# A decoder block with 32 experts: order of the last experts, and the size of the gate/up loads

**Profile.** The page is one execution under the profiler, slowest core; times in us unless marked ns, Lnnn a source line. Parts: engine busy times, 40 slices in busy tenths (PEclk is TensorE's granted clock), DMA queues, the critical chain, the costliest instruction groups (busy, mean ns, idle before and its releaser), DMA issues.

```text
span 1047.3 us, 12104 instructions
## 1 busy us (share of the span) xinstructions
PE 989.6 (94%) x4742; PEld 390.7 (37%) x4742; DVE 250.7 (24%) x670; ACT 142.0 (14%) x261; POOL 33.2 (3%) x36
## 2 busy tenths in 40 slices
PE   7999999999999999999999999999999999999996
PEld 6878533333333333322233322233333333332332
DVE  6998421211111111111111110111111111111012
ACT  3234311011100100111101100111111110110013
POOL 6060000000000000000000000000000000000000
PEclk9998999999999999999999999999999999999999
DMA  9993699999999999999999999999999999999994
GB/s 247 343 429 118 251 419 424 401 422 429 424 427 425 425 426 427 428 424 427 427 424 427 424 426 427 427 424 424 427 426 429 424 426 426 427 425 424 427 425 190
DMA packets 57188, 419.53 MB, mean 401 GB/s; under 512 B 5580, under 2 KB 22124, under 8 KB 24400
## 3 DMA queue, kind: packets, MB, share of 16 engines
q1 hardware_dynamic: 55888, 418.28, 96.5%
q0 software_dynamic: 688, 0.89, 0.4%
q10 hardware_dynamic: 592, 0.08, 0.1%
HBM read 418.18 MB, written 1.05 MB: 400 GB/s over the span
## 4 chain that ended last, share of the span: by engine, by line
PE 57%; DMA 38%; ACT 2%; issue 1%; SPq 1%; DVE 1%; POOL 0%; ACTq 0%; DVEq 0%
DMA dn_ring<-in_w_down 26%; PE bank L1138 22%; PE bank L1171 15%; DMA gu_ring<-in_w_gate_up 11%; PE bank L981 5%; PE bank L1121 3%; PE bank L1096 3%; PE bank L1002 3%; PE bank L1087 2%; ACT reg L546 1%; PE bank L1159 1%; SPq L305 1%; PE bank L1154 1%; DMA gu_ring<-in_lru_bx 1%; DMA xh<-in_x 0%
## 5 line engine op out<-in xcount | busy, mean ns | idle before, releaser
L1138 PE MATMUL bank<-gu_ring,reg 128*64 128x512 f32 x2048 | 449.8, 595 | 9.5 <-DMA gu_ring<-in_w_gate_up 8.7
L1138 PEld LDWEIGHTS bank<-gu_ring,reg 128*64 128x64 f32 x2048 | 143.6, 137 | 312.7 <-issue 293.4
L1171 PE MATMUL bank<-dn_ring,reg 128*64 128x512 f32 x1024 | 233.4, 598 | 26.5 <-DMA dn_ring<-in_w_down 19.1
L861 DVE TENSOR_SCALAR reg<-bank 128x256 f32<-128x256 f32 x64 | 24.2, 419 | 671.8 <-PE bank L1138 671.8
L1171 PEld LDWEIGHTS bank<-dn_ring,reg 128*64 128x64 f32 x1024 | 69.8, 136 | 169.4 <-issue 119.4
L541 ACT ACTIVATE reg<-reg 128x512 f32<-128x512 f32 x32 | 20.1, 629 | 503.4 <-DVE reg L861 503.4
L1121 PE MATMUL bank<-reg 64*128 64x512 f32 x256 | 63.6, 615 | 0.7 <-ACT reg L548 0.7
L1096 PE MATMUL bank<-xh,reg 128*64 128x512 f32 x264 | 62.3, 593 | 0.0
L981 PE MATMUL bank<-reg,gu_ring 128*128 128x272 f32 (+1 forms) x256 | 58.3, 390 | 0.8 <-DVE reg L635 0.8
L548 ACT ACTIVATE reg<-bank 128x512 f32<-128x512 f32 x32 | 19.1, 597 | 255.0 <-PE bank L1171 255.0
L981 PEld LDWEIGHTS bank<-reg,gu_ring 128*128 128x128 f32 x256 | 48.5, 190 | 10.0 <-issue 0.9
(11 more groups left out here) (223 smaller groups left out, 399.4 us busy)
## 6 DMA issues: line engine op xcount, KB each, us to landing
gu_ring<-in_w_gate_up SPq DMA_DIRECT2D x128, 2048.0 KB, 27.3
dn_ring<-in_w_down SPq DMA_DIRECT2D x128, 1024.0 KB, 20.8
gu_ring<-in_w_in SPq DMA_DIRECT2D x16, 512.0 KB, 8.6
dn_ring<-in_w_out SPq DMA_DIRECT2D x4, 1024.0 KB, 10.9
xh<-in_x SPq DMA_DIRECT2D x2, 512.0 KB, 4.1
out<-gu_ring SPq DMA_DIRECT2D x4, 256.0 KB, 2.4
gu_ring<-in_g_final SPq DMA_DIRECT2D x1, 512.0 KB, 24.4
cst<-in_shape_constants SPq DMA_DIRECT2D x1, 329.5 KB, 14.3
```

Of the source, the lines that this page charges most:

```text
L861: ins = V.tensor_scalar(half(xglu, b), glu_v[:, 0], 7.0, None, ALU.min)
L1138: ins = mm(gub[b][64 * h:64 * h + 64, :], xgT[:, j, :], gu_ring[:, s, j, 1024 * h + 512 * b:1024 * h + 512 * b + 512], start=False, stop=( ...
L1171: ins = mm(db[64 * h:64 * h + 64, :], actT[:, at:at + SLOTS], dn_ring[:, k, 512 * h:512 * h + 512], start=(k == 0), stop=(k == KD - 1))
```

**Timings so far.**

- time, median of 3 runs: 1050.7 us (1047.49 to 1050.81)
- the profiled execution, its own time: 1049.07 us
- its span: 1047.3 us
- TensorE matmuls busy: 989.6 us, 94%
- moved by DMA: 419.53 MB, mean 401 GB/s
- gate/up loads of 2 MB: 128, median 27.3 us from issue to landing
- down loads of 1 MB: 128, median 20.8 us from issue to landing
- TensorE waiting for down weights, from 200 us on: 19.1 us in 38 waits
- TensorE waiting for gate/up weights, from 200 us on: 8.7 us in 9 waits

**Reference program.**

```python
def moe_ffn(u, w_router, b_router, w_gu, b_gu, w_down, b_down):
    ...
    vals, idx = lax.top_k(logits, TOP_K)          # 4 of 32
    wts = jax.nn.softmax(vals, axis=-1)
    gates = jnp.einsum("nk,nke->ne", wts, jax.nn.one_hot(idx, N_EXPERTS, dtype=jnp.float32))
    def expert_step(acc, xs):
        wgu, bgu, wd, bd, g = xs
        hgu = tok @ wgu + bgu                     # 256 x 1024 @ 1024 x 2048
        x_glu = jnp.minimum(hgu[:, 0::2], SWIGLU_LIMIT)
        x_lin = jnp.clip(hgu[:, 1::2], -SWIGLU_LIMIT, SWIGLU_LIMIT)
        act = x_glu * jax.nn.sigmoid(SWIGLU_ALPHA * x_glu) * (x_lin + 1.0)
        out = act @ wd + bd                       # 1024 x 1024
        return acc + g[:, None] * out, None
...
h = h + moe_ffn(rms_norm(h, g_ffn), ...)
h = rms_norm(h, g_final)                          # 256 x 1024 out
```

**Change tried.** Experts 4 to 29 load gate/up in two halves of 4 MB, waited for and released by halves. Experts 2, 3, 30 and 31 keep quarters. Both gate/up loads of 30 and 31 are issued ahead of down 30 and down 31. The final gain is loaded early, to another place. On TensorE gate/up 31 goes ahead of down 30, the gather for a 33rd pass moves into the branch that needs it, and the last combine releases its four banks one by one; ScalarE's last copy of down goes to VectorE, and one of the four output stores to ScalarE's queue.

```diff
-        gfin = gu_ring[:, 1, 0, 0:D]
+        gfin = reg2[:, 0:D]
...
+            def gu_quarters(s, e, free):
+
+                for j in range(GP):
+                    sp.wait_ge(gu_used[s], free[j])
+                    sp.dma_start(gu_slot(s, j), gu_rows(e, j)).then_inc(gu_in[s][j], 16)
+
             def gu_load(s, e, done):
 
-                for j in range(GP):
-                    sp.wait_ge(gu_used[s], done * GP + (j + 1))
-                    sp.dma_start(gu_slot(s, j), gu_rows(e, j)).then_inc(gu_in[s][j], 16)
+                for j in range(2):
+                    sp.wait_ge(gu_used[s], done * 2 + (j + 3))
+                    sp.dma_start(gu_half(s, j), gu_half_rows(e, j)).then_inc(guh_in[s][j], 16)
...
+            sp.wait_ge(back_ps, 4)
+            sp.dma_start(gfin, g_final.partition_broadcast(P)).then_inc(gfin_in, 16)
+
+            for s in (1, 0):
+                gu_quarters(s, 3 - s, (1, 2, 3, 4))
+                dn_load(2 - s, 1 - s)
+            with sp.Fori(2, TURN) as g:
                 gu_load(1, g * 2, g - 1)
                 dn_load(g * 2 - 1, g * 2 - 2)
                 gu_load(0, g * 2 + 1, g - 1)
...
-            gu_load(1, NE - 2, NE // 2 - 2)
+            gu_quarters(1, NE - 2, (NE - 1, NE - 1, NE, NE))
+            gu_quarters(0, NE - 1, (NE - 1, NE - 1, NE, NE))
             dn_load(NE - 2, NE - 3)
-
-            gu_load(0, NE - 1, NE // 2 - 2)
             dn_load(NE - 1, NE - 2)
-
-            sp.wait_ge(gu_used[1], NE // 2 * GP)
-            sp.dma_start(gfin, g_final.partition_broadcast(P)).then_inc(gfin_in, 16)
...
-            for t in range(TT):
-                for b in range(2):
-                    h = slice(512 * b, 512 * b + 512)
-                    if b == 0 and t == 0 or b == 1 and t == 1:
-                        sp.wait_ge(out_act, t + 1)
-                    else:
-                        sp.wait_ge(out_ok, t + 1)
-                    sp.dma_start(out[0, t * P:(t + 1) * P, h], outb[:, t, h]).then_inc(out_done, 16)
+            for t, b in ((0, 1), (0, 0), (1, 0)):
+                h = slice(512 * b, 512 * b + 512)
+                if t == b:
+                    sp.wait_ge(out_act, 1)
+                else:
+                    sp.wait_ge(out_ok, t + 1)
+                sp.dma_start(out[0, t * P:(t + 1) * P, h], outb[:, t, h]).then_inc(out_done, 16)
...
+            sigmoid(NE - 2)
+            gather_copy(NE - 1)
+            gates_copy(NE - 2)
+            act_copy(NE - 2)
+            sigmoid(NE - 1)
+            act.wait_ge(y_ps, NE - 1)
+            nc.scalar.activation(yv, db[:, :], ACT.Copy).then_inc(y_ok, 1)
+            act_copy(NE - 1)
+            gates_copy(NE - 1)
...
+                act.wait_ge(fin_ev, 4)
...
+            act.wait_ge(out_act, 2)
+            act.dma_start(out[0, P:2 * P, 512:1024], outb[:, 1, 512:1024]).then_inc(out_done, 16)
...
+            expert(NE - 2, 1, NE // 2)
+            expert(NE - 1, 0, NE // 2, more=False)
+            v.wait_ge(y_ps, NE)
+            V.tensor_copy(yv, db[:, :]).then_inc(y_ok, 1)
...
-                    if last:
-                        ins.then_inc(bd_ps, 1)
-
-            def expert(n, s, loads, before, between=None, before_turn=None, before_down=None):
+                        if last:
+                            ins.then_inc(bd_ps, 1)
...
+                    if halves and j % 4 == 0:
+                        pe.wait_ge(guh_in[s][j // 4], loads * 16)
+                    if not halves and j % PK == 0:
...
-                    if j % PK == PK - 1:
+                    if j % freed == freed - 1:
                         ins.then_inc(gu_used[s], 1)
...
-                expert(g * 2, 1, g + 1, g * 2 - 1)
-                expert(g * 2 + 1, 0, g + 1, g * 2)
-
-            with pe.Fori(1, NE // 2 - 4) as g:
+                expert(g * 2, 1, g - 1, g * 2 - 1, halves=True)
+                expert(g * 2 + 1, 0, g - 1, g * 2, halves=True)
+
+            expert(2, 1, 2, 1)
+            expert(3, 0, 2, 2)
...
-            expert(NE - 2, 1, NE // 2, NE - 3)
-            expert(NE - 1, 0, NE // 2, NE - 2)
+            expert_up(NE - 2, 1, 3, NE - 3)
+            gate_up(NE - 1, 0, 3, NE - 2)
+            down(NE - 2)
+            act_turned(NE - 1)
+            combine(NE - 2)
+            pe.wait_ge(oh_ok, 2 * NE)
+            gates_turned(NE - 1)
+            pe.wait_ge(y_ok, NE - 1)
+            down(NE - 1)
             n_x = pe.value_load(qi[0:1, XCOLS:XCOLS + 1], min_val=0, max_val=XCOLS - 1)
             with pe.If(n_x > 0):
+                gather(NE, 2 * NE + 1)
+                turn_gathered(NE)
                 with pe.Fori(0, n_x) as q:
-                    expert(q + NE, 0, q + (NE // 2 + 1), q + (NE - 1))
+                    expert(q + NE, 0, q + (NE // 2 - 2), q + (NE - 1), halves=True)
                     pe.wait_ge(y_ok, q + (NE + 1))
+            pe.wait_ge(gT_ok, NE)
             combine(NE - 1, last=True)
```

More of the change, by code:

```diff
@@ L232, in build @@
         gu_in = [[sem(f"gu_in{s}_{j}") for j in range(GP)] for s in range(2)]
+        guh_in = [[sem(f"guh_in{s}_{j}") for j in range(2)] for s in range(2)]
         dn_in = [sem(f"dn_in{j}") for j in range(4)]
@@ L273, in gu_rows, with gu_half, gu_half_rows @@
             return gu_v[e, :, PK * F2 * j:PK * F2 * (j + 1)]
+        def gu_half(s, j):
+            return gu_ring[:, s, 4 * j:4 * j + 4, :].rearrange("p k n -> p (k n)")
+        def gu_half_rows(e, j):
+            return gu_v[e, :, 4 * F2 * j:4 * F2 * (j + 1)]
         def dn_slot(j):
@@ L343, in _ @@
             second_load(1)
-            with sp.Fori(1, TURN) as g:
+            sp.wait_ge(back_ps, 4)
[4 more added lines that the diff above has]
+            with sp.Fori(2, TURN) as g:
                 gu_load(1, g * 2, g - 1)
@@ L550, in _, with sigmoid, gates_copy, act_copy @@
             expert(0)
-            with act.Fori(1, NE) as n:
+            with act.Fori(1, NE - 2) as n:
                 expert(n)
+            def sigmoid(n):
+                act.wait_ge(glu_ok, n + 1)
+                nc.scalar.activation(sigm, xglu, ACT.Sigmoid, scale=1.702).then_inc(sg_ok, 1)
+            def gates_copy(n):
+                act.wait_ge(gT_ps, n + 1)
+                nc.scalar.activation(gT, gub[1][:, 0:SEQ], ACT.Copy).then_inc(gT_ok, 1)
+            def act_copy(n):
+                act.wait_ge(aT_ps, n + 1)
+                nc.scalar.activation(actT, gub[0][:, :], ACT.Copy).then_inc(aT_ok, 1)
+            sigmoid(NE - 2)
[7 more added lines that the diff above has]
+            gates_copy(NE - 1)
             act.wait_ge(q_ok, 1)
@@ L555, in _ @@
             with act.If(n_x > 0):
+                gather_copy(NE)
                 with act.Fori(0, n_x) as q:
@@ L577, in _ @@
             square(0, 1)
-            act.wait_ge(bd_ps, 2)
+            act.wait_ge(bd_ps, 3)
             square(1, 0)
@@ L843, in _, with expert @@
             base = step[0] + 1
-            def expert(n, s, use, between=None):
-                one_hot(n + 1)
+            def expert(n, s, use, between=None, more=True):
+                if more:
+                    one_hot(n + 1)
                 for t in range(TT):
@@ L852, in expert @@
                     between()
-                v.wait_ge(gu_used[s], use * GP)
+                v.wait_ge(gu_used[s], use * 2 + 2)
                 def half(a, b):
@@ L872, in expert @@
                 V.tensor_tensor(actv, lin, sigm, ALU.mult).then_inc(act_ok, 1)
-                select(n + 1)
-                gathered(n + 1)
+                if more:
+                    select(n + 1)
+                    gathered(n + 1)
             expert(0, 1, 1, between=list_places)
@@ L891, in _ @@
             v.wait_ge(q_ok, 1)
-            with v.Fori(1, NE // 2) as g:
+            with v.Fori(1, NE // 2 - 1) as g:
                 expert(g * 2, 1, g + 1)
                 expert(g * 2 + 1, 0, g + 1)
+            expert(NE - 2, 1, NE // 2)
+            expert(NE - 1, 0, NE // 2, more=False)
+            v.wait_ge(y_ps, NE)
+            V.tensor_copy(yv, db[:, :]).then_inc(y_ok, 1)
             v.wait_ge(q_ok, 1)
@@ L897, in _ @@
             with v.If(n_x > 0):
+                one_hot(NE)
+                select(NE)
+                gathered(NE)
                 with v.Fori(0, n_x) as q:
@@ L919, in scaled @@
                 V.tensor_scalar(outb[:, t, h], outb[:, t, h], rstd3[:, t:t + 1], None, ALU.mult).then_inc(out_ok, 1)
-            v.wait_ge(bd_ps, 1)
+            v.wait_ge(bd_ps, 2)
             gained(0, 1)
@@ L925, in _ @@
             sum_sq(0)
-            v.wait_ge(bd_ps, 2)
+            v.wait_ge(bd_ps, 4)
             gained(1, 1)
@@ L1122, in combine, with gate_up @@
                                  start=False, stop=True, skip_group_check=True)
-                    if last:
-                        ins.then_inc(bd_ps, 1)
-            def expert(n, s, loads, before, between=None, before_turn=None, before_down=None):
+                        if last:
```

(39 more changed lines are left out.)

**Outcome.** Run time stayed within half a per cent, down by 0.32%.

| | before | changed |
|---|---|---|
| time, median | 1050.33 us (7 runs, 1047.49 to 1050.91) | 1046.24 us (7 runs, 1042.67 to 1047.58) |
| ratio | 1 | 0.9968, 95% interval 0.9955 to 0.9981 |
| the profiled execution, its own time | 1049.07 us | 1046.5 us |
| its span | 1047.3 us | 1044.7 us |

The ratio is 3.4 us of 1050 (the medians lie 4.1 us apart). The time is inside the range that was given, but 3.4 us are less than half of the 7.1 us forecast.

The account below looks back on a forecast made before the run. From 180 us on the transfers were taken to bound the kernel. Load rate -3.6, end of down 31 -2.1, norm -1.1 and store -0.3 summed to -7.1 us, giving 1043.6 us, range 1040.3 to 1048.0.

Parts of the forecast that it names:

- the 3.5 us forecast for it: Reordered end: down 31 ending 2.1 us earlier, norm squares 1.1 us earlier, and a store from ScalarE's queue saving 0.3 us.
- The rate of the stream: Gate/up loads of 26 experts: two fewer loads each at 0.07 us fixed cost, 3.6 us less transfer time.
- slots are free long before the stream reaches them, so nothing starves: Gate/up loads in halves: later waits and releases would not idle the stream; no loss was put down for it.
- The forecast's own case for a slower kernel: 4 MB loads no faster, stream idle some 7 us around the turn and before down 31: about 1054 us; slower 0.05.
- The order of the last experts: Last experts: down 31 follows gate/up 31, down 30 and combine 30, ending at about 1034.7 instead of 1036.8 us, -2.1 us.
- only moved: Load of the final gain, 1.2 us: it only moves ahead, so down 31's last quarter still lands at about 1032 us.
- The norm: After the last combine: ScalarE's table load comes earlier and squares start at the first bank, -1.1 us.
- the fourth store: Output at the end: a store issued from ScalarE's queue saves about 0.3 us.
- the quarters of 30 and 31 absorb: Last experts: TensorE trails the stream by up to 3.5 us more with halves, and quarters of 30 and 31 absorb that.

**Why 7.1 us were forecast and 3.4 us came.**

Times from t0 are counted here from the start of expert 0's gate/up matmuls, as the part ahead of it varied by 3.7 us between profiles.

The main cause of the outcome: the reordered end alone is worth what was measured, and the 4 MB loads give back at two places what they save in 26 experts. With the end alone and every gate/up load left at 2 MB, the kernel took 1044.49 us, 0.9958 of the kernel before; the whole change took 1046.24 us, 0.9968. The halves alone came to 0.9986. Between the profiles of the first two, the larger loads save 26 x 0.15 = 3.9 us; the first load of expert 4 goes out 3.4 us later (68.14 against 64.76 us from t0), because it waits for half a slot; and behind the last weights of expert 29 the changed kernel needs 1.3 us more. That leaves it 0.8 us behind at the end, as measured (918.13 against 917.32 us from t0). That the time lies in the stated range is in part luck: the end brought about 1 us more than the 3.5 us forecast for it, while the loads brought nothing.

- **The rate of the stream was right.** The forecast took 0.07 us off for each load saved, two per expert. The period of an expert, up to expert 20, fell from 29.53 to 29.38 us. The Trainium skill (DMA: Bandwidth & Descriptors, Bandwidth) has larger single transfers nearer the peak, 341 GB/s at 1 MB and 425 GB/s at 16 MB, issued from GpSimd; in this queue of loads from SyncE the trace agrees in direction, with 426 and then 428 GB/s in 400 to 660 us.

- **The step that failed: "slots are free long before the stream reaches them, so nothing starves".** That was read off the experts from 900 us on, where loads wait in a long queue, and taken for all. At expert 2 the queue is empty: in 190 to 195 us the stream ran at 293 GB/s even before, waiting for TensorE to release a quarter. With the first half of the slot to wait for, the first load of expert 4 went out 8.68 us after expert 2's matmuls began instead of 4.96 us, and the stream fell to 77 GB/s. By the bytes missing in 190 to 200 us this cost 3.4 us, by the time of that load from t0 3.0 us. The slice of 401 GB/s among slices of 419 and more, in the profile of the kernel before, was visible beforehand and was passed over. The forecast's own case for a slower kernel had the stream idle behind coarser releases, but placed that around expert 20 and before down 31. With experts 4 and 5 back in quarters the stretch has its 297 GB/s again, and the profile, counted from the first gate/up matmul, ends 3.3 and 3.2 us earlier in two profiles; timed on the same chip the kernel took 1044.45 us against 1046.32 us, with intervals of the ratios that still overlap. With the wait made longer by half a slot the kernel took 1053.17 us against the same 1046.32 us, clear of the noise. By the Trainium skill (DMA: Bandwidth & Descriptors, Anatomy of one DMA) a wait on a semaphore is held by the issuing sequencer, and DMA engines only consume what is queued; the trace agrees, in the changed kernel SyncE's next issue is at 194.71 us and the stream comes back right behind it, 77 GB/s in 190 to 195 us and 347 in the 5 us after.

- **TensorE hid it in the usual views.** Between 200 and 396 us TensorE waits for no weights in the changed kernel, and it is busy 95% of the span. The loss comes out at the next place where the stream leads: at down 19 the changed kernel, which has saved 2.4 us by 16 experts of 0.15 us, stands 0.6 us behind the one before.

- **The order of the last experts was undersized.** Forecast for it: down 31 ends 2.1 us earlier, held by the landing of its own last quarter. With the end alone, at 2 MB loads, the last combine starts 4.05 us earlier from t0, and down 31 waits for none of its weights. What counts is the work behind the last wait: 16.57 us behind gate/up 31 before, 12.89 us behind down 30 with the new order, 3.7 us less; the other 0.4 us are earlier weights. The 0.5 MB of the final gain, 1.2 us at 426 GB/s, were put down as only moved, with the last quarter still landing at the same time. They now cross in 120 to 130 us, where the stream had stood at 121 GB/s (215 in the changed kernel), and no longer stand in the last loads. With rate and gap on top the last combine of the changed kernel starts 3.3 us earlier, where the forecast had 5.7 us (3.6 and 2.1).

- **The norm was oversized.** The forecast had 1.1 us for squares that start at the first bank and 0.3 us for the fourth store. From the last combine's start to the end, 9.79 us became 9.38 us, 0.4 us less instead of 1.4. The squares did start earlier, 1.12 us after the combine instead of 1.84, but the second root still stands behind the first scaling on ScalarE: it comes 4.92 us after the combine's start, before 5.13 us.

- **The other step that failed: "the quarters of 30 and 31 absorb" TensorE's lag.** They absorb it only in part. The last half of expert 29 leaves 7.09 us of matmuls behind its landing, a quarter 3.65 us. From the wait for expert 29's last weights to the last combine it took 73.16 and 72.95 us in two profiles of the changed kernel, and 73.29 and 73.06 us with experts 4 and 5 in quarters, but 71.90 us with the new end and 2 MB loads throughout: 1.1 to 1.4 us more with halves. With experts 4 and 5 in quarters those weights of expert 29 came 3.9 us earlier (from t0) than with 2 MB loads, but gate/up 31, ahead of which TensorE waited for no further weights, started only 2.75 us earlier: 1.1 us are TensorE's lag. The last quarter of down 30 was awaited only 2.6 us earlier as well, so the stream had lost some time too; why, no run shows.

**What to carry to other kernels.**

A larger load saves a fixed cost per load, and it also waits for and releases a larger piece of its buffer. Before merging loads, do not go by the average rate of the stream, but look for its thinnest place. Here the slice where GB/s dipped was one where each load went out the moment its piece of the buffer came free, and there the size of the released piece set the stream. Keep small pieces at such a place and merge elsewhere. And where profiles of two kernels are compared for 3 us in 1000, count from a common event behind the parts that vary.

**What the hardware showed beyond that.**

- A stop of the stream of 3 to 5 us at 195 us arrived almost whole 500 us later although TensorE waited for no weights for 200 us in between: 5.4 us later at the issue, 5.25 us later at down 19.
- TensorE's granted clock fell for a short while at varying places: to a mean of 0.71 in 185 to 190 us (before) and 0.66 there (changed), with none there in two of the eight profiles. In the changed kernel it stood at 0.50, the lower of its two levels, from 933 to 936 us. What came just ahead of the falls near 933 us (changed) and 965 us (the kernel with the longer wait) were waits of 1.97 and 1.96 us for a half of the weights; 32 matmuls then took 8.78 instead of 7.09 us. Not every such wait was followed by one (1.93 us at 903 us, with 7.09 us behind it). A fall in expert 2 delays the release of its slot, and so the stream.
- Loads of 1 MB and 2 MB one behind the other in a full queue cost about 0.07 us each beyond their bytes: an estimate from 4.90 us between two landings of 2 MB and 2.48 us between two of 1 MB. The period of an expert bears it out, 0.15 us less with two loads fewer.
